# Latent norms per token with columns of their own, and a reordered modulation, in a two-block transformer kernel

### What is the reference?

```python
mod = silu(c) @ w_ada + b_ada                       # 6 x 1024 values, from a vector c
sh_a, sc_a, g_a, sh_f, sc_f, g_f = split(mod, 6)
h = rmsnorm(x) * (1 + sc_a) + sh_a
proj = h @ w_in                                     # 10 blocks of 128 columns in the kernel
qa, ka, va, q_lat, kv_lat, k_rope = split(proj)     # q_lat: 2 blocks, kv_lat: 1 block
# latent attention starts from
q  = (rmsnorm(q_lat)  * mla_q_norm)  @ w_mla_q_up
kv = (rmsnorm(kv_lat) * mla_kv_norm) @ w_mla_kv_up
# rmsnorm(x) = x * rsqrt(mean(x*x) + 1e-6), per token
```

### What was edited?

The latent norms get a class of their own. Their squares are summed per token into four columns (one per 128 tokens), mean and reciprocal are taken on 128 x 4 values, ScalarE's root writes them out 128 wide, and four transposes spread them into a bank that VectorE reads. Their normalisation uses one fused operation per block in the place of two. In the modulation the loads of all sixteen blocks come ahead of the first weights, the first norm's sums come ahead of raw block 4, the order of columns and raw blocks is changed, GpSimd's two weight splits go to VectorE, and the table of the root is loaded early. In the last stage one weight split moves behind the inverse of the final norm, and the spread comes one step later.

```diff
+class LatentNorms:
+    def square(self, act, n, src):
+        if n == 2:
+            act.wait_ge(self.summed, 1)
+        act.activation(self.sq[:, n % 2, :], src, ACT.Square).then_inc(self.squared, 1)
+    def sums(self, pe, n, ones_column):
+        squares = [0, 1] if n == 0 else [2]
+        pe.wait_ge(self.squared, squares[-1] + 1)
+        if n:
+            pe.wait_ge(self.step, 1)
+        for t in range(TT):
+            for i in squares:
+                mm = pe.matmul(self.columns[:, n * TT + t:n * TT + t + 1], self.sq[:, i % 2, t * P:t * P + P], ones_column,
+                               start=i == squares[0], stop=i == squares[-1])
+        mm.then_inc(self.summed, 1)
+    def inverse(self, dve, n):
+        r = self.r[:, n, :]
+        dve.wait_ge(self.summed, n + 1)
+        dve.tensor_scalar(r, self.columns[:, n * TT:n * TT + TT], 1.0 / ((2 - n) * P), EPS, ALU.mult, ALU.add).then_inc(self.step, 1)
+        dve.wait_ge(self.step, 2 * n + 1)
+        dve.reciprocal(r, r).then_inc(self.step, 1)
+    def root(self, act, n):
+        act.wait_ge(self.step, 2 * n + 2)
+        act.activation(self.wide[:, n, :].rearrange("p (t c) -> p t c", c=P),
+                       self.r[:, n, :].unsqueeze(2).broadcast_to([P, TT, P]), ACT.Sqrt).then_inc(self.rooted, 1)
+    def spread(self, pe, n):
+        pe.wait_ge(self.rooted, n + 1)
+        for t in range(TT):
+            c = slice(t * P, t * P + P)
+            mm = pe.transpose(self.banks[n][:, c], self.wide[:, n, c], self.ident)
+        mm.then_inc(self.spread_done, 1)
...
# loads
-                for m in range(4, 10):
+                for m in range(4, ADA_A):
                     ada_load(m)
-                stream.loads(sp, 0, 2)
-                for m in range(10, ADA_A):
-                    ada_load(m)
-                stream.loads(sp, 2, 4)
+                stream.loads(sp, 0, 4)
# GpSimd
-                for s in range(2):
-                    stream.split_lo(pool, s)
# TensorE
-                ada(4)
                 for k in range(KD):
                     pe.wait_ge(norms.sq_ready, k + 1)
                     pe.matmul(norms.bank, ones[:], x_square(k), ...)
                 column(2)
+                ada(4)
                 column(3)
                 ada(9)
                 column(4)
+                ada(11)
                 column(5)
-                ada(11)
                 ada(14)
-                column(6)
                 ada(15)
-                for a in range(7, len(ADA_FOLD)):
+                for a in range(6, len(ADA_FOLD)):
                     column(a)
...
                     if j == KROPE:
-                        norms.sums(pe, ones[:], 1, KD, 2)
+                        latent_norms.sums(pe, 0, ones[:, 0:1])
+                    if j == K:
+                        latent_norms.sums(pe, 1, ones[:, 0:1])
+                    if j in (K, Q0):
+                        latent_norms.spread(pe, j - K)
                     if KROPE < j:
                         n = j - 1 - KROPE
                         rotation.pe(pe, n, ...)
-                    if j == K:
-                        norms.sums(pe, ones[:], 2, KD + 2, 1)
# ScalarE
-                scale(0)
-                scale(1)
+                for b in range(4):
+                    scale(b)
+                act.wait_ge(ones_in, 16)
+                out_norms.load_root(act, ones)
                 stream.split_hi(act, 0)
+                scale(4)
                 stream.split_hi(act, 1)
-                scale(2)
-                scale(3)
-                scale(4)
...
                     if j == KVLAT:
-                        norms.squares(act, KD, [lat[:, i, :] for i in range(3)])
+                        for i in range(2):
+                            latent_norms.square(act, i, lat[:, i, :])
+                    if j == KROPE:
+                        latent_norms.square(act, 2, lat[:, 2, :])
+                        latent_norms.root(act, 0)
                     if j == K:
-                        norms.root(act, 1)
+                        latent_norms.root(act, 1)
+                        normed.act(act, KD, latn_hi, 2)
                     if j == Q0:
-                        norms.root(act, 2)
-                        normed.act(act, KD, latn_hi, 2)
-                    if j == Q0 + 1:
                         normed.act(act, KD + 2, latn_hi[:, 2:3, :], 1)
# VectorE
+                    if a >= len(ADA_FOLD) - 2:
+                        stream.split_lo(dve, a - (len(ADA_FOLD) - 2))
...
+                    if j == KROPE:
+                        latent_norms.inverse(dve, 0)
                     if j == K:
-                        norms.inverse(dve, 1, KD + 2, 2 * P)
+                        latent_norms.inverse(dve, 1)
+                        dve.wait_ge(latent_norms.spread_done, 1)
+                        normed.dve_scaled(dve, lambda k: lat[:, k, :], ps[:, 7, :], lambda k: col("mla_q_norm", k), None,
+                                          latn_hi, latn_lo, KD, 2)
                     if j == Q0:
-                        norms.inverse(dve, 2, KD + 3, P)
-                        dve.wait_ge(norms.rstd_ready, 2)
-                        normed.dve(dve, KD, ..., norms.rstd[:, 1, :], ...)
-                    if j == Q0 + 1:
-                        dve.wait_ge(norms.rstd_ready, 3)
-                        normed.dve(dve, KD + 2, ..., norms.rstd[:, 0, :], ...)
+                        dve.wait_ge(latent_norms.spread_done, 2)
+                        normed.dve_scaled(dve, lambda k: lat[:, 2, :], ps[:, 4, :], lambda k: col("mla_kv_norm"), None,
+                                          latn_hi[:, 2:3, :], latn_lo[:, 2:3, :], KD + 2, 1)
# last stage
-        SPLIT_AT, SUMS_AT, INVERSE_AT, ROOT_AT, SPREAD_AT, SCALE_AT = 13, 21, 22, 23, 24, 25
+        SPLIT_LO_AT = 23
+        SPLIT_AT, SUMS_AT, INVERSE_AT, ROOT_AT, SPREAD_AT, SCALE_AT = 13, 21, 22, 23, 25, 26
...
                     if i == INVERSE_AT:
+                        final.inverse(dve)
+                    if i == SPLIT_LO_AT:
                         stream.split_lo(dve, 12)
-                        final.inverse(dve)
```

More of the change, by code:

```diff
@@ L394, in spread, with __init__ @@
         mm.then_inc(self.spread_done, 1)
+class LatentNorms:
+    def __init__(self, ctx, nc, tag, columns, banks, sq, wide, ident):
+        self.columns, self.banks, self.sq, self.wide, self.ident = columns, banks, sq, wide, ident
+        self.r = ctx.enter_context(nc.sbuf_tensor(tag + "_r", [P, 2, TT], F32))
+        sem = lambda n: nc.alloc_semaphore(tag + "_" + n)
+        self.squared, self.summed, self.step, self.rooted, self.spread_done = (sem("squared"), sem("summed"), sem("step"), sem("rooted"),
+                                                                              sem("spread"))
+    def square(self, act, n, src):
[28 more added lines that the diff above has]
+        mm.then_inc(self.spread_done, 1)
 class Normed:
@@ L404, in __init__ @@
         self.lo_done = nc.alloc_semaphore(tag + "_lo_done")
[L406 to L429, removed]
     def act(self, act, first, hi, blocks, shift=None):
@@ L438, in act, with dve_scaled @@
             ins.then_inc(self.hi_done, 1)
-    def dve_scaled(self, dve, x, rstd, gain, shift, hi, lo):
+    def dve_scaled(self, dve, x, rstd, gain, shift, hi, lo, first=0, blocks=KD):
         def rest(k):
-            dve.wait_ge(self.hi_done, k + 1)
-            full = self.full[:, k % 2, :]
+            n = first + k
+            dve.wait_ge(self.hi_done, n + 1)
+            full = self.full[:, n % 2, :]
             if shift is None:
@@ L450, in rest @@
             ins.then_inc(self.lo_done, 1)
[L452 to L455, removed]
+        for k in range(blocks):
+            n = first + k
+            if n >= 2:
+                dve.wait_ge(self.lo_done, n - 1)
+            dve.scalar_tensor_tensor(out=self.full[:, n % 2, :], in0=x(k), scalar=gain(k), in1=rstd, op0=ALU.mult,
                                      op1=ALU.mult).then_inc(self.full_ready, 1)
@@ L458, in dve_scaled @@
                 rest(k - 1)
-        rest(KD - 1)
+        rest(blocks - 1)
 class Rotation:
@@ L741, in mixer1 @@
         rotation = Rotation(ctx, nc, "a_rot", [ps[:, 2, :], ps[:, 3, :]])
+        latent_norms = LatentNorms(ctx, nc, "a_lat", ps[:, 5, 0:2 * TT], [ps[:, 7, :], ps[:, 4, :]], norms.sq, norms.rstd, ident[:])
         turn = Turn(ctx, nc, "a_turn", [ps[:, 2, :], ps[:, 3, :]], ident[:])
@@ L1172, in _ @@
                         rotation.dve(dve, n, qh[0:MLA_QK, n - 6, :], tab["C_mla"][:], tab["S_mla"][:], kept, j, slice(0, MLA_QK))
+                    if j == KROPE:
+                        latent_norms.inverse(dve, 0)
                     if j == K:
-                        norms.inverse(dve, 1, KD + 2, 2 * P)
+                        latent_norms.inverse(dve, 1)
+                        dve.wait_ge(latent_norms.spread_done, 1)
```

(13 more changed lines are left out.)

### What does the profiler show before the change?

How to read it: one execution, slowest core, us unless ns; L and a number is a source line. 1 busy time by engine, 2 the same in 40 slices (tenths; PEclk the granted TensorE clock), 3 DMA queues, 4 the chain that set the end, 5 groups by cost and what they waited for, 6 DMA issues and landing times. The chain is left out here.

```text
span 2319.1 us, 30967 instructions
## 1 busy us (share of the span) xinstructions
PE 2264.2 (98%) x10633; PEld 1856.6 (80%) x10633; DVE 1330.4 (57%) x2459; ACT 791.9 (34%) x1225; POOL 1105.1 (48%) x727
## 2 busy tenths in 40 slices
PE   9889999999999999999999999999999999999999
PEld 7667787888888888888888888878887678888887
DVE  6476667899764222222248888888875755333322
ACT  4254532232333222222233333333343444222211
POOL 0059653455788888888027888778601300000000
PEclk8999999999999999999999999999999999999999
DMA  6123236634577777666758999999932102222232
GB/s 263 64 91 110 82 119 239 232 132 146 132 182 191 145 145 145 144 146 144 273 191 320 358 374 345 348 351 362 342 142 100 35 10 82 100 98 91 95 100 86
DMA packets 177647, 409.00 MB, mean 176 GB/s; under 512 B 55712, under 2 KB 97568, under 8 KB 170528
## 3 DMA queue, kind: packets, MB, share of 16 engines
q1 hardware_dynamic: 115296, 315.53, 40.4%
q0 software_dynamic: 61696, 84.12, 14.0%
q10 hardware_dynamic: 576, 8.39, 1.0%
HBM read 347.00 MB, written 60.95 MB: 176 GB/s over the span
## 5 line engine op out<-in xcount | busy, mean ns | idle before, releaser
L1737 DVE TENSOR_TENSOR w_lo<-w_raw,w_hi 128x1024 fp32r<-128x1024 f32 x228 | 280.0, 1228 | 479.3 <-ACT w_hi L1619 369.9
L59 PE MATMUL ps<-p_h_hi,w_hi 128*128 128x512 f32 x1152 | 453.4, 394 | 1.5 <-POOL w_lo L1444 0.8
L1472 POOL DMA_INDIRECT gates<-p_tok,p_g_cell x256 | 414.4, 1619 | 78.0 <-issue 78.0
L60 PE MATMUL ps<-p_h_lo,w_hi 128*128 128x512 f32 x1152 | 448.7, 389 | 0.0
L61 PE MATMUL ps<-p_h_hi,w_lo 128*128 128x512 f32 x1152 | 448.6, 389 | 0.0
L1619 ACT ACTIVATE w_hi<-w_raw 128x1024 fp32r<-128x1024 f32 x143 | 151.6, 1060 | 470.6 <-PE ps L61 461.1
L59 PE MATMUL ps<-w_hi,p_w_hi 128*128 128x512 f32 x768 | 301.1, 392 | 6.6 <-DVE p_w_lo L1886 5.3
L60 PE MATMUL ps<-w_lo,p_w_hi 128*128 128x512 f32 x768 | 301.3, 392 | 0.0
L61 PE MATMUL ps<-w_hi,p_w_lo 128*128 128x512 f32 x768 | 300.2, 391 | 0.0
L59 PEld LDWEIGHTS ps<-p_h_hi,w_hi 128*128 128x128 f32 x1152 | 216.5, 188 | 47.4 <-POOL w_lo L1444 2.5
L61 PEld LDWEIGHTS ps<-p_h_hi,w_lo 128*128 128x128 f32 x1152 | 216.3, 188 | 45.3
(11 more groups left out here) (413 smaller groups left out, 3783.4 us busy)
## 6 DMA issues: line engine op xcount, KB each, us to landing
w_raw<-U_d SPq DMA_DIRECT2D x128, 512.0 KB
w_raw<-V_d SPq DMA_DIRECT2D x128, 512.0 KB
activations<-p_q SPq DMA_DIRECT2D x128, 192.0 KB
w_raw<-w_gu_d SPq DMA_DIRECT2D x44, 512.0 KB, 3.5
w_raw<-w_ada_d SPq DMA_DIRECT2D x32, 512.0 KB, 3.5
gates<-p_dense POOLq DMA_DIRECT2D x16, 1024.0 KB, 7.1
p_big<-activations SPq DMA_DIRECT2D x8, 1536.0 KB
p_h_lo<-activations SPq DMA_DIRECT2D x8, 1536.0 KB
```

Source lines behind the costliest of these rows:

```text
L59: pe.matmul(out, w_hi, x_hi, start=start, stop=False)
L60: pe.matmul(out, w_hi, x_lo, start=False, stop=False)
L1472: pool.indirect_dma_start(g_cells, bass.IndirectOffsetOnAxis(ap=g_cell[:, t, s:s + 1], axis=0), tok[:, 2, t, s:s + 1], None, compute_op=AL ...
L1737: dve.tensor_tensor(lo[:, r % 2, :], raw[:, r, :], hi[:, r % 2, :].bitcast(F32), ALU.subtract).then_inc(lo_ready, 1)
```

### What were the times without the change?

| | |
|---|---|
| median of 3 runs | 2318.56 us (2316.55 to 2320.79) |
| the profiled execution's own time | 2320.85 us |
| its span in the profile | 2319.1 us |
| TensorE busy | 2264.2 us (98%) |
| VectorE busy | 1330.4 us (57%) |
| ScalarE busy | 791.9 us (34%) |
| GpSimd busy | 1105.1 us (48%) |

### What happened to the run time?

Faster: a run takes 0.81% less time than it did.

The changed kernel takes 2301.02 us (median of 4 runs, 2298.90 to 2304.76), against 2319.44 us for the kernel before (4 runs beside it). The ratio is 0.9919, with a 95% interval of 0.9899 to 0.9939. That is faster by 18.4 us, where 11.5 us were forecast. The profiled execution took 2301.09 us, with a span of 2299.3 us.

What follows compares the result with a forecast made beforehand. TensorE was taken to bound the input projections, waiting for VectorE where it pauses. From 2318.56 us, 11 us for the projections and 0.5 us for the modulation, with zero for the last stage, gave 2307 us; range 2301 to 2313 us.

Steps and rivals of the forecast that it cites:

- TensorE waits for VectorE at block Q0, and the projections get about 11 us shorter: Input projections: Q0 waits 4.56 us for VectorE to empty the norms' shared bank; without it about 11 us less.
- the 31.75 us assumed: Input projections: five undisturbed blocks Q0 to V at 6.35 us each should need 31.75 us.
- The long reciprocals delay the weight halves: Input projections: long reciprocals and the normalisation delay weight halves of later blocks; no size of its own.
- Everything behind it should shift with it: Stages behind the input projections: they hang on this chain and should shift with it; no further gain counted.
- Modulation: 0.5 us won: Modulation, a TensorE chain with VectorE idle 4.25 us up to the last column: 0.5 us won in all.
- the move of block 4: Modulation: moving raw block 4 behind the norm sums may win 1.6 us.
- Raw block 9: Modulation: sums finish earlier, so block 9 may fall to the slow rate, 3.55 us instead of 1.93 us.
- VectorE's collision with GpSimd's weight split: Modulation: VectorE no longer collides with GpSimd's split, but takes that work over in its idle time; no separate size.
- The shift in the last stage is zero: Last stage: the shift there counted as zero.
- The way to slower that the prediction named: Blocks K and Q0: ScalarE waits for VectorE; late weight halves with half speed behind give 2322 us; slower 0.04.

### Why was the prediction too small?

The forecast counted 11 us for the input projections, 0.5 us for the modulation and nothing for all that follows; the kernel got 18.4 us faster. The main cause of the gain is the latent norms' new structure. With that part alone the kernel took 2307.18 us against 2320.07, which is 12.9 us by the medians and 11.8 us by the measured ratio of 0.9949. The prediction had this cause and nearly its size. The step that failed is the rest of its sum: three places that it held for rigid or nearly free: the up-projections, counted as a mere shift, gave 3.25 us; the last stage, counted as zero, some 2.6 us; the modulation some 2 us for 0.5. That these add up to the missing 6.9 us within 1 us is in part luck, since the modulation and the stages behind the up-projections wander by 1 us or more between executions.

**"TensorE waits for VectorE at block Q0, and the projections get about 11 us shorter": right, 10.4 us.** From the end of the modulation to the first up-projection it took 80.08 us before, 69.69 us after, and 69.40 us with the latent norms alone. The rows before account for it: waits of 4.56, 1.38 and 1.17 us, and two blocks behind them that began at half speed (granted clock 0.50 from 85 to 90 us) and took 8.47 and 7.76 us for 6.35, so 10.6 us in all; none of these stands after the change. The five blocks from Q0 on take 32.70 us against the 31.75 us assumed. Of the difference 0.43 us is the second spread inside Q0; the rest is a pace of about 6.46 us for a block without waits in all four kernels with the new norms, against about 6.35 us in the four with the old ones, and its cause is open.

**"The long reciprocals delay the weight halves": a part of it, to which no size was given.** With a 512-wide reciprocal put back beside each short one, at the new places, only 1.8 of the 10.4 us came back. With a separate bank alone, at the old places, 3.9 us were won: TensorE's wait of 4.56 us went, but the later waits of 1.38 and 1.17 us became 3.45 and 1.17, because ScalarE still stood 9.14 us for the second inverse. By difference some 4.7 us are left for the rest of the new structure: where inverses, roots and normalisation stand, and the fused operation. The change takes the first inverse in VectorE's idle time ahead of the rotation and the second a block earlier than before. That share was not run by itself, and it is rough: in the three traces with the old norms unchanged the stretch took 80.08, 78.28 and 80.27 us.

**"Everything behind it should shift with it": wrong, it gained 3.25 us more.** The up-projections took 33.85 us before and 30.60 after. They aren't rigid: VectorE's rotations there run beside GpSimd's modulation products, and several operations with two inputs in SBUF took 1.8 to 2.3 us for 0.7. One late rotation held TensorE for 2.88 us, with a granted clock of 0.66 in the 5 us around it. This is TensorE's row in the kernel before:

```profile
141.06 1.74 PE L477 MATMUL ps<-a_rot_x,a_pair_mla 128*128 128x512 f32 x2 [2.88 <-ACT a_rot_x L1036]
```

With GpSimd held back until later the stretch took 28.15 us, so GpSimd's products cost it 5.7 us before. The Trainium skill (SBUF — State Buffer, section Who interferes with whom) says that a VectorE instruction with two SBUF inputs contends with a GpSimd instruction that reads SBUF, and one with at most one such input, outside the two-port modes, doesn't; the trace agrees (0.68 us for the one that reads a bank). It isn't always VectorE that loses: at 133.91 us an operation with two SBUF inputs kept its 0.68 us, and GpSimd's beside it took 1.58 us for 0.45. The rows of the two in the kernel before:

```profile
133.91 0.68 DVE L489 TENSOR_TENSOR a_rot_t<-a_rot_x,a_C_mla 128x512 f32<-128x512 f32 x1
```

```profile
133.33 1.58 POOL L855 TENSOR_TENSOR a_partial<-a_product 128x128 f32<-128x128 f32 x1
```

What the latent norms seem to change is how far GpSimd reaches into the stretch. This link is read from the traces; no run moved it alone. GpSimd's first burst of products ended 16.7 us after the first up-projection before (140.9 against 124.23), 11.4 us after it with the change, and 13.0 us with the separate bank alone, where the stretch took 32.25 us. The burst starts with a load into a slot of the weight ring, which goes out once the slot's old weights are split on VectorE (at 117.94 us before, right behind the split). That split came 6.4 us into its projection block before (116.69 against 110.30), behind ScalarE's wait of 4.34 us for the second norm's normalisation, and 1.5 us into the same block with the change (98.76 against 97.31). VectorE's and ScalarE's rows before:

```profile
116.69 1.23 DVE L132 TENSOR_TENSOR w_lo<-w_raw,w_hi 128x1024 fp32r<-128x1024 f32 x1 [2.02 <-ACT w_hi L124]
```

```profile
113.24 0.63 ACT L435 ACTIVATE a_latn_hi<-a_normed_full 128x512 fp32r<-128x512 f32 x1 [4.34 <-DVE a_normed_full L423]
```

And VectorE's row after:

```profile
98.76 1.23 DVE L132 TENSOR_TENSOR w_lo<-w_raw,w_hi 128x1024 fp32r<-128x1024 f32 x1 [2.47 <-ACT w_hi L124]
```

**"Modulation: 0.5 us won": too small, but one trace of each kernel overstates it.** The traces before and after show 3.64 us. Four traces with the old order of the modulation ended it at 44.15, 44.08, 42.18 and 41.40 us, and three with the new order at 40.51, 40.69 and 41.21: means of 42.95 and 40.80, so some 2 us. The rest of the 3.64 us is the moment at which TensorE's clock rose in that one execution of the kernel before. The kernel with the new modulation alone measured a ratio of 0.9983 (0.9967 to 0.9999). With raw block 4 put back ahead of the sums in the changed kernel the modulation ended at 38.29 us in one execution, so the move of block 4, from which the forecast hoped for 1.6 us, isn't shown to win anything. Two steps of the forecast failed. Raw block 9, feared to fall to the slow rate of 3.55 us, took 2.01 us (2.71 and 1.93 us in the two other traces with the new order). And VectorE's collision with GpSimd's weight split, which the forecast named and set off against VectorE's idle time, had cost more than that: in two of the four traces with the old order, those in which the fast rate came early, TensorE waited 1.77 and 2.14 us for a fold stretched to 2.3 us beside it, which takes 0.29 us after the change. Here are the split and the fold in the kernel before:

```profile
25.10 4.98 POOL L132 TENSOR_TENSOR w_lo<-w_raw,w_hi 128x1024 fp32r<-128x1024 f32 x2 [24.64 <-ACT w_hi L124]
...
27.91 2.32 DVE L1135 TENSOR_TENSOR a_v_swa<-a_normed_x 128x128 f32<-128x128 f32 x1
```

TensorE's wait for that fold, with the latent norms alone and the old modulation:

```profile
30.24 0.38 PE L899 MATMUL ps<-ones,a_v_swa 128*128 128x1 f32 x2 [1.77 <-DVE a_v_swa L1162]
```

And the fold after the change:

```profile
25.47 0.29 DVE L1156 TENSOR_TENSOR a_v_swa<-a_normed_x 128x128 f32<-128x128 f32 x1
```

**"The shift in the last stage is zero": wrong, some 2.6 us.** The prediction put this step at nothing and gave no reason. TensorE waited 2.63 us for the root of the final norm, behind a table load of 1.28 us on ScalarE. TensorE's rows there, before and after:

```profile
1876.97 0.65 PE L345 MATMUL ps<-ident,b_rot_t 128*128 128x128 f32 x4 [2.63 <-ACT b_rot_t L339]
```

```profile
1858.40 0.65 PE L345 MATMUL ps<-ident,b_rot_t 128*128 128x128 f32 x4
```

With the inverse ahead of the weight split and the spread one step later, the root is done in time. From the last stage's normalisation to its first output projection it took 151.9, 153.0, 153.5, 152.8 and 151.9 us in the five traces with the old order of this stage, and 150.0 us in each of the three with the new one; the wait of 2.63 us stands in all five and in none of the three. No kernel had this step alone.

The way to slower that the prediction named, ScalarE waiting for VectorE inside blocks K and Q0, is in the trace and harmless. ScalarE stands 3.50 us at the second root, and TensorE has no wait in those blocks. ScalarE's row after the change:

```profile
81.01 0.63 ACT L431 ACTIVATE a_norms_rstd<-a_lat_r 128x512 f32<-128x512 f32 x1 [3.50 <-DVE a_lat_r L427]
```

### What carries over to other kernels?

When one wait goes, look for the one that it hid: a separate bank removed a wait of 4.56 us and won 3.9 us, since a later wait grew from 1.38 to 3.45 us, and only the whole structure won 10.4. Where a long operation on a side engine stands can count for more than its length; two 3.35 us reciprocals cost 1.8 us once the first stood in idle time. A stage behind the change isn't rigid if another engine runs free of TensorE's order into it: ask how that overlap moves. A stage that a sum puts at nothing needs a reason, as the other terms do: the last stage held a wait of 2.63 us that the change removed.

### What did the runs show of the hardware?

TensorE's rate in the first 30 us differs between executions of the same instruction order. The first norm's sums began with the following rows, first in the kernel before, then in the kernel with the latent norms alone, whose order of TensorE instructions is the same up to there:

```profile
20.15 3.76 PE L898 MATMUL ps<-a_norms_sq,ones 128*128 128x512 f32 x4
```

```profile
19.01 1.96 PE L921 MATMUL ps<-a_norms_sq,ones 128*128 128x512 f32 x4
```

Those are the two levels, 1.2 and 2.4 GHz. In the kernel before the fast one came near 25 us, behind some 5 us of these sums, and in the other near 18 us, in the raw block ahead of them. The modulation ended at 44.15 and at 41.40 us. The granted clock is listed as 1.00 in both up to 30 us; there the durations tell the rate. A stage that is compared by one trace each can be off by these 3 us.
